# Post-LN trunk on one core: sigmoids ahead of the tap copies, and normalised rows kept in natural order

## The chip, the cores and the metric

The kernel runs on one core of a Trainium2 chip. The metric is the device time of one launch in microseconds (us). TensorE (PE in the rows) does the matrix products, VectorE (DVE) and ScalarE (ACT) the elementwise work, GpSimd (POOL) some small products and the release of weight buffers; SyncE (SP) issues the weight transfers.

## The reference

All float32, one sequence of 256 tokens, model width 1024, two layers. Layer 0 mixes with a convolution, layer 1 with attention, and each is followed by the same kind of mixture of 16 experts:

```
mod = c_act @ w_ada[l] + b_ada[l]              # sh1, sc1, g1, sh2, sc2, g2
h = x * (1 + sc1) + sh1
layer 0:  u = h @ w_pw1 + b_pw1;  u = u[:, :D] * sigmoid(u[:, D:])
          y = causal depthwise conv of 31 taps over u, + b_dw
          y = silu(layer_norm(y)) @ w_pw2 + b_pw2
layer 1:  q, k, v from h and x; forget-gate attention; y = o @ w_o
x = layer_norm(ALPHA * x + (1 + g1) * y)
h = x * (1 + sc2) + sh2
y = grouped top-2 mixture of 16 experts: (silu(h @ w_gate[e]) * (h @ w_up[e])) @ w_down[e]
x = layer_norm(ALPHA * x + (1 + g2) * y)
```

## The kernel before, in words

The kernel is written engine by engine; order on each engine is the order of the code, and semaphores tie the engines together. SyncE streams 234 weight tiles of 2 MB through a ring of 8 buffers (9 in the expert stages, the ninth in `work`). A tile can be issued only when the tile that last used its buffer has been read by TensorE; in the expert stages GpSimd counts TensorE's finished halves and frees the buffers.

**Opening.** TensorE multiplies the first modulation weights (`ada_load`, L826), turns x (`turn_h`, L886), makes columns of the modulation vector (`columns`, L862), turns 36 small rows of constants into columns (L1091), turns the layer-norm gains (L1095), and then does `w_pw1` in eight steps f = 0 to 7 (L1118). Ahead of step 2 it spreads the convolution's taps (L1106). ScalarE copies the constants (L692), the gains (L694) and the taps (L698, L699), and after that takes the sigmoid of each step (L707). VectorE multiplies (L1575) and runs the taps of five of the eight channel groups (L1587, L1592) in a hand-written order, `DVE_STEPS`. The other three groups are convolved by TensorE (L1136, L1147) with stacks of taps that GpSimd makes (L523), two buffers for three stacks. The mean over channels (L1161) waits for all eight.

**Expert stages.** Tokens are packed in blocks of 32 slots; an expert takes one to three blocks here. For each block, `hidden_of` multiplies gate and up (L1002), gathers the next block's rows from `hs` (`sum_x`, L981: eight matmuls that stream `hs`, four of them side by side in column tiles), turns the product (L1013) and the gathered rows (L993). `result_of` adds the last block's output (L1030) and multiplies down (L1002). The slots of the gathered rows go from TensorE to ScalarE (L652), back (L993), and through VectorE (L1506, L1508) to the next block. Of an expert with several blocks all `hidden_of` come first, and its gate and up tiles are freed by the last of them.

**Between them.** `close_sublayer` does the post-norm on VectorE; the normalised rows go to `hs`, one half written by VectorE (L1389), the other by ScalarE (L642). Both write `hs` in a permuted order of features (`chunks`, `by_chunk`: feature (h, p, k) to place (h, k, p)), so that TensorE's turning and gather read runs without gaps. `keep_x` (L1351) later scales and shifts these rows into `xs`, reading and writing in that permuted view.

In a trace a float32 matmul stands twice (two weight loads, two matmul records).

Of the kernel before, what the change touches and what calls it, by code (L numbers as in the profile page):

```python
# [9 lines left out]
ALU = mybir.AluOpType  # L10
ACT = mybir.ActivationFunctionType
# [11 lines left out]
def trunk_kernel(nc, x, c, w_ada, b_ada, ln_mix_g, ln_mix_b, ln_ffn_g, ln_ffn_b,  # L23
# [92 lines left out]
    with ctx:  # L116
# [270 lines left out]
        def by_chunk(a):  # L387
            return a.rearrange("s (h p k) -> s h k p", h=2, k=KH)

        def chunks(tile, t):  # L390
            return tile[:, t, :].rearrange("s (h k p) -> s h k p", h=2, k=KH)

        def stacks(i):
            tile = hs[:, :, :].rearrange("p t d -> p (t d)")
            return tile[:, (i % 2) * D:(i % 2 + 1) * D].rearrange("p (g m c) -> p g m c", g=4, c=32)
# [65 lines left out]
        def _(pool):  # L461
# [97 lines left out]
            pool.wait_ge(spread_used, SPREADS0)  # L559
            for r, w in enumerate((ln_mix_g, ln_mix_b, ln_ffn_g, ln_ffn_b)):  # L560
                pool.dma_start(lnrows[32 * r:32 * r + 1, :], w[1:2, :]).then_inc(rows_in[1], 16)
            pool.wait_ge(col_copied, 4)
            affine(OF_FFN1, MIX_G + 1, MIX_B + 1, (6, 0), (5, 1))
            pass_tiles_on(1)

# [2 lines left out]
        def _(act):  # L568
# [49 lines left out]
            def layer_norm_root(groups=None):  # L618

                l, of_moe = divmod(norms[0] // TT, 2)  # L620
                if of_moe:
                    act.wait_ge(sums_done, STRIPS * (l + 1))
                else:
                    act.wait_ge(y_ready, l + 1)
                for t in range(TT):
                    if of_moe:
                        if STRIPS == 4:
                            y, dst = PS[:, 0:STRIPS, QUART * t:QUART * (t + 1)], hs[:, t, :].rearrange("p (b n) -> p b n", b=STRIPS)
                        else:
                            y, dst = PS[:, 2 * t:2 * t + 2, :].rearrange("p b n -> p (b n)"), hs[:, t, :]  # L630
                    else:
                        y, dst = PS[:, 2 * t:2 * t + 2, :].rearrange("p b n -> p (b n)"), hs[:, t, :]
                    act.activation(dst, y, ACT.Copy).then_inc(y_read, 1)
                if groups is not None:
                    copy_cols(7, groups)
                for t in range(TT):
                    act.wait_ge(ln_var, norms[0] + 1)
                    act.activation(rstd[:, t:t + 1], mv[:, t, 1:2], ACT.Sqrt, bias=eps[:, 0:1]).then_inc(ln_sd, 1)
                    norms[0] += 1
                if norms[0] < 2 * TT * DEPTH:  # L640
                    act.wait_ge(shift_ready, norms[0] // TT)
                    act.activation(chunks(hs, 1), by_chunk(xs[:, 1, :]), ACT.Identity, bias=negm[:, 0:1],  # L642
                                   scale=rstd[:, 1:2]).then_inc(n_half, 1)

            def moe(l):
# [28 lines left out]
                for e in range(E):  # L674
# [4 lines left out]
                    with act.Fori(0, blocks) as j:  # L679
# [11 lines left out]
            act.wait_ge(cols_turned, 1)  # L691
            act.activation(colv[:, :, :], PS[:, 6, 0:KD * 40].rearrange("p (k r) -> p k r", r=40)[:, :, 0:NROWS],  # L692
                           ACT.Copy).then_inc(cols_copied, 1)
            act.activation(lncol[:, :, :], PS[:, 6, 384:384 + 8 * KD].rearrange("p (k r) -> p k r", r=8),  # L694
                           ACT.Copy).then_inc(lncol_copied, 1)
            act.wait_ge(taps_spread, 1)
            spread4 = PS[:, 7, 0:4 * 64].rearrange("p (g k m) -> p g k m", g=4, k=KD)
            act.activation(taps4[:, :, :, 0:FOURS - 1], spread4[:, :, :, 0:FOURS - 1], ACT.Copy).then_inc(taps_copied, 1)  # L698
            act.activation(taps4[0:96, :, :, FOURS - 1:FOURS], spread4[0:96, :, :, FOURS - 1:FOURS],  # L699
                           ACT.Copy).then_inc(taps_copied, 1)  # L700
            act.wait_ge(cols_copied, 1)

            for f in range(KD):
                act.wait_ge(u_mm, f + 1)
                if f >= 2:
                    act.wait_ge(u_ready, f - 1)
                act.activation(SG[:, f % 2, :], PS[:, f, SEQ:2 * SEQ], ACT.Sigmoid,  # L707
                               bias=colv[:, f, ROW_BB:ROW_BB + 1]).then_inc(sig_ready, 1)

            def take_shifted(n):  # L710
                act.wait_ge(u_shifted, n + 1)
# [27 lines left out]
            moe(0)  # L739
            layer_norm_root((3, 4))  # L740
            copy_hT(acol[:, OF_KV, 0, :], acol[:, OF_KV, 1, :], 2)
            for b in range(4):
                act.wait_ge(k_done, 1)
                act.activation(KT[:, 2 * b:2 * b + 2, :], PS[:, b, :].rearrange("p (k t) -> p k t", k=2),
                               ACT.Copy).then_inc(k_copied, 1)
# [43 lines left out]
                if 1 <= i <= PAIRS:  # L789
                    take_pT(i - 1)  # L790
            layer_norm_root()
            copy_cols(7, (5, 6))
            copy_hT(acol[:, OF_FFN1, 0, :], acol[:, OF_FFN1, 1, :], 4)
            moe(1)
            layer_norm_root()
# [7 lines left out]
        def _(pe):  # L803
# [87 lines left out]
            def turn_n(norms):  # L891
                pe.wait_ge(h_ready, norms)
                pe.wait_ge(n_half, norms)
                turn_h(lambda t, k: hs[:, t, k * P:(k + 1) * P])

            def h_there():
                pe.wait_ge(hT_copied, 4 * hs_turned[0])
# [42 lines left out]
            def moe(index, l):  # L940
# [35 lines left out]
                def sum_x(n):  # L976

                    pe.wait_ge(G_built, n + l)
                    for t in range(TT):
                        for q in range(STRIPS):  # L980
                            last = pe.matmul(X_ps[SLOTS * q:SLOTS * (q + 1), :], G[:, t, :],  # L981
                                             hs[:, t, q * QUART:(q + 1) * QUART], start=(t == 0),
                                             stop=(t == TT - 1), tile_position=(0, SLOTS * q),
                                             skip_group_check=True)
                            if t == q == 0:
                                behind(last)
                    last.then_inc(X_summed, 1)
# [100 lines left out]
            columns(5, ((modv[0], 0),))  # L1088
            pe.wait_ge(colrows_in, COLROWS)
            for k in range(KD):  # L1090
                pe.transpose(PS[:, 6, k * 40:k * 40 + NROWS], colrows[0:NROWS, k * P:(k + 1) * P],  # L1091
                             ident[0:NROWS, 0:NROWS])
            pe.wait_ge(lnr_in, 16 * 4)
            for k in range(KD):
                last = pe.matmul(PS[:, 6, 384 + 8 * k:392 + 8 * k], by_chunk(brow[32:40, :])[:, k // KH, k % KH, :],  # L1095
                                 ident[32:40, 32:40], start=True, stop=True, tile_position=(32, 0), skip_group_check=True)
            last.then_inc(cols_turned, 1)
            h_there()
            for f in range(KD):
                if f == 2:  # L1100
                    pe.wait_ge(cols_copied, 1)
                    pe.wait_ge(lncol_copied, 1)
                    for q in range(4):
                        for s in range(4):
                            of_shift = colv[:, :, s:TAPS:4]
                            last = pe.matmul(PS[32 * s:32 * s + 32, 7, 64 * q:64 * (q + 1)].rearrange("p (k m) -> p k m", k=KD)[:, :, 0:of_shift.shape[2]],  # L1106
                                             ident[:, 32 * q:32 * q + 32], of_shift, start=True, stop=True,
                                             tile_position=(0, 32 * s), skip_group_check=True)
                    last.then_inc(taps_spread, 1)
                if f == 7:  # L1110
                    pe.wait_ge(taps_copied, 2)
                for g in range(2):
                    for j in range(4):
                        if f == g == 0:
# [77 lines left out]

            def ffn_rows():
                pe.wait_ge(ada_added, 6)
                spread_ln(2, 6)
                spread_ln(3, 4)

            project_T(L_WK, 0, k_done, between=(ffn_rows,))
# [101 lines left out]
            spread_mod(modv[1], 2, 4)  # L1300
            ada(L_ADA1_G2, 6)
            pe.wait_ge(ada_added, 7)
            columns(7, ((modv[1], 1), (modv[1], 2)))
            turn_n(3)
            moe(L_MOE1, 1)
            spread_mod(modv[1], 5, 4)
# [5 lines left out]
        def _(dve):  # L1312
# [34 lines left out]
            def with_row(bank, dst, src, op, done=None):  # L1347

                row = spread_banks(bank)
                for t in range(TT):  # L1350
                    last = dve.tensor_tensor(dst(t), src(t), row if done is not None else by_chunk(row), op)  # L1351
                    if done is not None:
                        last.then_inc(done, 1)
                if done is None:
                    last.then_inc(spread_used, 1)
                    dve.wait_ge(spread_used, spreads[0])

            def keep_x(banks):

                x_of = lambda t: by_chunk(xs[:, t, :])  # L1360
                with_row(banks[0], x_of, lambda t: chunks(hs, t), ALU.mult)
                with_row(banks[1], x_of, x_of, ALU.add)

            def close_sublayer(ada_next=None, done=None):
# [21 lines left out]
                if done is None:  # L1386
                    dve.scalar_tensor_tensor(out=negm[:, 0:1], in0=mv[:, 1, 0:1], scalar=-1.0, in1=rstd[:, 1:2],
                                             op0=ALU.mult, op1=ALU.mult).then_inc(shift_ready, 1)
                    dve.tensor_scalar(chunks(hs, 0), by_chunk(xs[:, 0, :]), mv[:, 0, 0:1], rstd[:, 0:1],  # L1389
                                      ALU.subtract, ALU.mult).then_inc(h_ready, 1)  # L1390
                    if ada_next is not None:
                        add_ada(*ada_next, 6)
                    return
# [308 lines left out]
```

## Time and profile before

| | us |
|---|---|
| median of 3 runs | 1414.67 |
| lowest, highest | 1411.3, 1419.48 |
| the profiled execution, its own time | 1419.15 |
| its span, first to last instruction | 1417.4 |
| TensorE busy in it (matmuls) | 1126.7 |
| VectorE, ScalarE, GpSimd busy | 413.5, 188.2, 30.4 |

The profile is of one execution. Busy shares are averages over stages with different limits; what bounds a stage is read from the chain of waits and from the stage's own windows.

### The profile page before, as it was taken

What the parts mean: (1) busy time and instruction counts of PE and PEld (TensorE: products, weight loads), DVE (VectorE), ACT (ScalarE), POOL (GpSimd) and SP (SyncE); (2) the same over time, 40 slices, a digit from 0 to 9 for tenths busy, and PEclk for the clock granted to TensorE, in tenths of its full rate; (3) what the DMA queues carried; (4) which work ended last, traced back from release to release, by engine and by line L of the source; (5) the groups of instructions that cost most, each with busy time, mean ns of one, the idle gap of its engine ahead of it and who ended that gap; (6) DMA issues with size and microseconds to landing.
All of it is one profiled execution on the core that took longest, in us unless ns stands there. A gap on an engine that the chain in (4) does not pass through costs nothing.

```text
span 1417.4 us, 30700 instructions
## 1 busy us (share of the span) xinstructions
PE 1126.7 (79%) x13016; PEld 652.4 (46%) x13016; DVE 413.5 (29%) x1320; ACT 188.2 (13%) x446; POOL 30.4 (2%) x67
## 2 busy tenths in 40 slices
PE   3898998666999559855999989786699996796666
PEld 1684443333555225422574774443256662453333
DVE  0099237111333112211331340551123231131115
ACT  0011221000111001100110330220011110010001
POOL 3012000000000000000000000000000000000000
PEclk9799989888999889988999999688899998899887
DMA  9808859999999999999994031879999799999980
GB/s 373 375 5 358 374 230 424 424 424 427 425 396 424 424 424 427 424 425 424 416 412 170 28 120 60 356 295 424 424 425 403 307 412 425 426 424 423 426 351 30
DMA packets 49298, 494.73 MB, mean 349 GB/s; under 512 B 4239, under 2 KB 4255, under 8 KB 9004
## 3 DMA queue, kind: packets, MB, share of 16 engines
q1 hardware_dynamic: 48176, 490.75, 83.0%
q10 hardware_dynamic: 700, 2.36, 0.4%
q8 instruction: 77, 1.26, 0.4%
q0 software_dynamic: 320, 0.16, 0.1%
q14 instruction: 25, 0.20, 0.0%
HBM read 492.20 MB, written 1.05 MB: 348 GB/s over the span
## 4 chain that ended last, share of the span: by engine, by line
PE 47%; DMA 39%; DVE 10%; ACT 2%; issue 1%; SPq 0%; DVEq 0%; POOLq 0%
PE PS L1002 22%; DMA ring<-in_w_up_dram 21%; DMA ring<-in_w_gate_dram 15%; PE PS L909 6%; DVE work L1592 5%; DMA ring<-in_w_pw_dram 3%; PE PS L1030 2%; PE PS L1222 2%; PE PS L981 2%; PE PS L826 2%; PE PS L927 2%; PE PS L993 1%; PE PS L1269 1%; PE PS L1118 1%; ACT work L652 1%
## 5 line engine op out<-in xcount | busy, mean ns | idle before, releaser
L1002 PE MATMUL PS<-ring,work 128*32 128x256 f32 x8064 | 523.8, 415 | 178.6 <-DMA ring<-in_w_gate_dram 79.0
L1002 PEld LDWEIGHTS PS<-ring,work 128*32 128x32 f32 x8064 | 279.1, 118 | 404.5 <-issue 126.8
L1518 DVE TENSOR_TENSOR work<-work,PS 128x256 f32<-128x256 f32 x47 | 19.8, 421 | 558.9 <-PE PS L1002 558.0
L909 PE MATMUL PS<-ring,work 128*128 128x512 f32 x192 | 83.1, 593 | 0.5 <-ACT work L778 0.5
L1002 PE MATMUL PS<-work 128*32 128x256 f32 x960 | 60.8, 395 | 23.4 <-DMA work<-in_w_down_dram 12.2
L826 PE MATMUL PS<-ring,cact 128*32 128x512 f32 x448 | 60.8, 696 | 22.6 <-DMA ring<-in_w_ada_dram 22.6
L1592 DVE SCALAR_TENSOR_TENSOR work<-work,colv 128x256 f32<-128x256 f32 x150 | 64.8, 488 | 1.2
L981 PE MATMUL PS<-hs,work 128*32 128x256 f32 x784 | 56.9, 410 | 9.7 <-DVE work L1486 8.8
L652 ACT ACTIVATE work<-PS 128x256 f32<-128x256 f32 x49 | 18.8, 383 | 323.0 <-PE PS L981 323.0
L1118 PE MATMUL PS<-work,ring 128*128 128x256 f32 x256 | 59.6, 397 | 2.5 <-DMA ring<-in_w_pw_dram 2.5
L1030 PE MATMUL PS<-work 32*128 32x256 f32 x784 | 56.1, 400 | 3.0 <-ACT work L666 1.0
L909 PEld LDWEIGHTS PS<-ring,work 128*128 128x128 f32 x192 | 36.3, 190 | 46.1 <-issue 45.3
L1118 PEld LDWEIGHTS PS<-work,ring 128*128 128x128 f32 x256 | 51.0, 200 | 10.6 <-DMA ring<-in_w_pw_dram 2.9
L656 ACT ACTIVATE work<-PS 128x256 f32<-128x256 f32 x47 | 18.0, 383 | 276.0 <-PE PS L1002 276.0
L1002 PEld LDWEIGHTS PS<-work 128*32 128x32 f32 x960 | 32.0, 113 | 49.2 <-DMA work<-in_w_up_dram 15.3
L1495 DVE TENSOR_SCALAR work<-slots,late,share 128x128 f32<-128x128 f32 x196 | 54.3, 340 | 0.6 <-DVE xs L1351 0.5
L666 ACT ACTIVATE work<-PS 128x256 f32<-128x256 f32 x47 | 18.0, 383 | 244.8 <-PE PS L1002 244.8
L981 PEld LDWEIGHTS PS<-hs,work 128*32 128x32 f32 x784 | 28.9, 121 | 31.8 <-DVE work L1486 11.7
L826 PEld LDWEIGHTS PS<-ring,cact 128*32 128x32 f32 x448 | 14.7, 122 | 61.2 <-issue 47.4
L1030 PEld LDWEIGHTS PS<-work 32*128 32x128 f32 x784 | 35.4, 184 | 14.0 <-ACT work L666 7.6
L1506 DVE TENSOR_TENSOR work<-PS,acol 128x256 f32<-128x256 f32 x49 | 20.8, 424 | 70.8 <-PE PS L993 70.8
L1527 DVE COPY work<-PS 128x256 f32<-128x256 f32 x47 | 20.0, 425 | 64.0 <-PE PS L1030 64.0
(239 smaller groups left out, 878.8 us busy)
## 6 DMA issues: line engine op xcount, KB each, us to landing
ring<-in_w_gate_dram SPq DMA_DIRECT2D x64, 2048.0 KB, 31.1
ring<-in_w_up_dram SPq DMA_DIRECT2D x54, 2048.0 KB, 30.9
ring<-in_w_down_dram SPq DMA_DIRECT2D x54, 2048.0 KB, 32.3
ring<-in_w_ada_dram SPq DMA_DIRECT2D x24, 2048.0 KB, 17.4
work<-in_w_up_dram SPq DMA_DIRECT2D x10, 2048.0 KB, 29.7
work<-in_w_down_dram SPq DMA_DIRECT2D x10, 2048.0 KB, 28.1
ring<-in_w_pw_dram SPq DMA_DIRECT2D x6, 2048.0 KB, 39.7
ring<-in_w_ada_kv_dram SPq DMA_DIRECT2D x4, 2048.0 KB, 10.5
```

The lines of the kernel that those rows point to most:

```text
L652: act.activation(Xg, X_ps, ACT.Copy).then_inc(X_copied, 1)
L826: last = pe.matmul(PS[32 * q:32 * q + 32, bank, :], cact[:, k:k + 1].to_broadcast([P, 32]), quarter(index + j, kk, 2)[:, q * BANK:(q + 1) ...
L909: last = pe.matmul(PS[:, banks + 2 * t + q, :], rows[:, k, t * P:(t + 1) * P], quarter(index + h, kk, KH)[:, q * BANK:(q + 1) * BANK], sta ...
L927: last = pe.matmul(PS[:, banks + f // 2, (f % 2) * SEQ:(f % 2 + 1) * SEQ], quarter(index + h, kk, KH)[:, f * P:(f + 1) * P], hT[:, k, :], ...
L981: last = pe.matmul(X_ps[SLOTS * q:SLOTS * (q + 1), :], G[:, t, :], hs[:, t, q * QUART:(q + 1) * QUART], start=(t == 0), stop=(t == TT - 1) ...
L1002: last = pe.matmul(dst[SLOTS * s:SLOTS * (s + 1), :], rows[:, cc, SLOTS * q:SLOTS * (q + 1)], quarter(load + h, kk, KH)[:, QUART * s:QUART ...
L1030: last = pe.matmul(sums(t, s), GWT[SLOTS * s:SLOTS * (s + 1), t * P:(t + 1) * P], yb[SLOTS * s:SLOTS * (s + 1), :], start=False, stop=(clo ...
L1118: last = pe.matmul(PS[:, f, g * SEQ:(g + 1) * SEQ], quarter(L_PW1 + j, kk, 2)[:, g * D + f * P:g * D + (f + 1) * P], hT[:, k, :], start=(k ...
L1222: last = pe.matmul(PS[:, (i + 1) % 2, SEQ:2 * SEQ], quarter(L_WQ + k // KH, k % KH, KH)[:, i * P:(i + 1) * P], hT[:, k, :], start=(k == 0) ...
L1495: last = dve.tensor_scalar(GW[i][:, t, :, :], every, late[i][:, t:t + 1], share[i][:, t:t + 1], ALU.is_equal, ALU.mult)
L1506: dve.tensor_tensor(to, XT_ps.rearrange("p (c q s) -> p c q s", c=NC, q=STRIPS), over[0], ALU.mult).then_inc(XT_begun, 1)
L1592: ins = dve.scalar_tensor_tensor(out=CV[:, fc, :], in0=U[:, fc, j:j + SEQ], scalar=colv[:, fc, j:j + 1], in1=CV[:, fc, :], op0=ALU.mult, o ...
```

## The change

Three things are changed. (1) In the opening ScalarE takes the sigmoids of steps 0 and 1 first and copies taps and gains after them; TensorE turns the gains inside step 2 instead of ahead of step 0. (2) `hs` holds the normalised rows in the order of the features. The producers and `keep_x` read and write without gaps; TensorE's turning and the gather now read every fourth element (16 bytes apart). (3) The columns of one third of layer 1's modulation are made in the stage after the first experts (`ffn_rows`), not ahead of the second experts.

```
-                    act.activation(chunks(hs, 1), by_chunk(xs[:, 1, :]), ACT.Identity, bias=negm[:, 0:1],
+                    act.activation(hs[:, 1, :], xs[:, 1, :], ACT.Identity, bias=negm[:, 0:1],
                                    scale=rstd[:, 1:2]).then_inc(n_half, 1)
...
+            def copy_taps():
+                act.wait_ge(taps_spread, 1)
+                spread4 = PS[:, 7, 0:4 * 64].rearrange("p (g k m) -> p g k m", g=4, k=KD)
+                act.activation(taps4[:, :, :, 0:FOURS - 1], spread4[:, :, :, 0:FOURS - 1], ACT.Copy).then_inc(taps_copied, 1)
+                act.activation(taps4[0:96, :, :, FOURS - 1:FOURS], spread4[0:96, :, :, FOURS - 1:FOURS],
+                               ACT.Copy).then_inc(taps_copied, 1)
+                act.activation(lncol[:, :, :], PS[:, 6, 384:384 + 8 * KD].rearrange("p (k r) -> p k r", r=8),
+                               ACT.Copy).then_inc(lncol_copied, 1)
...
             for f in range(KD):
...
                 act.activation(SG[:, f % 2, :], PS[:, f, SEQ:2 * SEQ], ACT.Sigmoid,
                                bias=colv[:, f, ROW_BB:ROW_BB + 1]).then_inc(sig_ready, 1)
+                if f == 1:
+                    copy_taps()
...
-                turn_h(lambda t, k: hs[:, t, k * P:(k + 1) * P])
+                turn_h(lambda t, k: by_chunk(hs[:, t, :])[:, k // KH, k % KH, :])
...
                             last = pe.matmul(X_ps[SLOTS * q:SLOTS * (q + 1), :], G[:, t, :],
-                                             hs[:, t, q * QUART:(q + 1) * QUART], start=(t == 0),
+                                             by_chunk(hs[:, t, :])[:, q // 2, NC * (q % 2):NC * (q % 2 + 1), :], start=(t == 0),
...
                 if f == 2:
                     pe.wait_ge(cols_copied, 1)
-                    pe.wait_ge(lncol_copied, 1)
+                    pe.wait_ge(lnr_in, 16 * 4)
+                    for k in range(KD):
+                        pe.matmul(PS[:, 6, 384 + 8 * k:392 + 8 * k], by_chunk(brow[32:40, :])[:, k // KH, k % KH, :],
+                                  ident[32:40, 32:40], start=True, stop=True, tile_position=(32, 0),
+                                  skip_group_check=True)
...
-                if f == 7:
-                    pe.wait_ge(taps_copied, 2)
+                if f == 6:
+                    pe.wait_ge(lncol_copied, 1)
...
             def ffn_rows():
                 pe.wait_ge(ada_added, 6)
+                columns(4, ((modv[1], 1),))
                 spread_ln(2, 6)
+                pe.wait_ge(col_copied, 4)
                 spread_ln(3, 4)
...
-            columns(7, ((modv[1], 1), (modv[1], 2)))
+            columns(7, ((modv[1], 2),))
...
-                x_of = lambda t: by_chunk(xs[:, t, :])
-                with_row(banks[0], x_of, lambda t: chunks(hs, t), ALU.mult)
+                x_of = lambda t: xs[:, t, :]
+                with_row(banks[0], x_of, lambda t: hs[:, t, :], ALU.mult)
...
-                    dve.tensor_scalar(chunks(hs, 0), by_chunk(xs[:, 0, :]), mv[:, 0, 0:1], rstd[:, 0:1],
+                    dve.tensor_scalar(hs[:, 0, :], xs[:, 0, :], mv[:, 0, 0:1], rstd[:, 0:1],
```

How it moves instructions, on TensorE in the opening, from the columns (L862, L865 after the change) through the second step of `w_pw1`. Line numbers of the changed kernel are 3 to 5 higher for the same code. Before:

```order
L862 MATMUL PS<-ident,modv 128x4 x4
L1091 MATMUL PS<-ident,work 128x36 x8
L1095 MATMUL PS<-ident,work 128x8 x8
L1118 MATMUL PS<-work,ring 128x256 x32
L1106 MATMUL PS<-colv,ident 32x64 x3
```

and after:

```order
L865 MATMUL PS<-ident,modv 128x4 x4
L1094 MATMUL PS<-ident,work 128x36 x8
L1121 MATMUL PS<-work,ring 128x256 x32
L1103 MATMUL PS<-ident,work 128x8 x8
L1109 MATMUL PS<-colv,ident 32x64 x3
```

The eight small matmuls on the gains (L1095, now L1103) have moved from ahead of steps 0 and 1 to behind them.

On ScalarE at the same place, from the copy of the constants to the sigmoids. Before:

```order
L692 ACTIVATE colv<-PS 128x288 [waits cols_turned]
L694 ACTIVATE lncol<-PS 128x64
L698 ACTIVATE work<-PS 128x32x7 [waits taps_spread]
L699 ACTIVATE work<-PS 96x32
L707 ACT_TABLE_LOAD [waits u_mm]
L707 ACTIVATE work<-PS,colv 128x256 [waits cols_copied]
L707 ACTIVATE work<-PS,colv 128x256 [waits u_mm]
```

and after:

```order
L689 ACTIVATE colv<-PS 128x288 [waits cols_turned]
L707 ACT_TABLE_LOAD [waits u_mm]
L707 ACTIVATE work<-PS,colv 128x256 [waits cols_copied]
L707 ACTIVATE work<-PS,colv 128x256 [waits u_mm]
L695 ACTIVATE work<-PS 128x32x7 [waits taps_spread]
L696 ACTIVATE work<-PS 96x32
L698 ACTIVATE lncol<-PS 128x64
```

The first two sigmoids no longer stand behind a copy that waits for the taps to be spread.

On TensorE in the stage between the experts, around `ffn_rows` (L927, now L930, is the key projection). Before:

```order
L886 MATMUL PS<-ident,hs 128x128 x16
L927 MATMUL PS<-work,ring 128x256 x32
L851 MATMUL PS<-lnrows,ones 128x512 x4
L927 MATMUL PS<-work,ring 128x256 x32
L909 MATMUL PS<-ring,work 128x512 x32
```

and after:

```order
L889 MATMUL PS<-ident,hs 128x128 x16
L930 MATMUL PS<-work,ring 128x256 x32
L865 MATMUL PS<-ident,modv 128x4 x4
L854 MATMUL PS<-lnrows,ones 128x512 x4
L930 MATMUL PS<-work,ring 128x256 x32
```

Four small matmuls (L865) have come in between the halves of the key projection; as many are gone ahead of the second experts.

## Rows read from the trace of the kernel before

**Rows 1.** The page: DMA share in 40 slices, and the chain by engine.

```profile
DMA  9808859999999999999994031879999799999980
PE 47%; DMA 39%; DVE 10%; ACT 2%; issue 1%; SPq 0%; DVEq 0%; POOLq 0%
```

**Rows 2.** The chain of waits in the opening: start us, us, what.

```profile
56.66 13.17 PE PS L1118 x52
69.82 1.12 PE PS L1106 x26
...
143.85 3.73 PE PS L1161 x16
```

**Rows 3.** Instructions in order of time, opening: start, us, engine, line, idle before.

```profile
45.59 3.89 PE L1095 MATMUL PS<-ident,work 8*128 8x8 f32 x16 [3.46 <-DMA work<-in_ln_ffn_b_dram]
...
78.03 0.47 ACT L707 ACTIVATE work<-PS,colv 128x256 f32<-128x256 f32 x1 [4.45 <-PE PS L1118]
...
87.90 0.47 DVE L1575 SCALAR_TENSOR_TENSOR work<-PS,colv,work 128x256 f32<-128x256 f32 x1
...
127.00 8.18 POOL L523 TENSOR_TENSOR hs<-lane,work 128x256 f32<-128x256 f32 x4 [50.39 <-PE PS L1147]
...
135.24 5.29 PE L1147 MATMUL PS<-work,hs 128*32 128x256 f32 x64 [3.06 <-POOL hs L523]
...
140.68 0.47 ACT L719 ACTIVATE work<-PS,colv 128x256 f32<-128x256 f32 x1 [7.66 <-PE PS L1147]
```

**Rows 4.** The chain of waits: small matmuls with stepped and gapless weights, and their neighbours.

```profile
152.37 7.00 PE PS L826 x64
...
193.10 3.83 PE PS L862 x16
196.93 8.55 PE PS L826 x64
...
210.36 1.04 PE PS L953 x8
...
898.25 3.90 PE PS L862 x16
```

**Rows 5.** The tap spread of the opening: its matmuls' ns (min/median/max), first and last start.

```profile
L1106 PE MATMUL PS<-colv,ident x32: 266/300/304, 69.8 to 70.6; 128*32 128x64 f32 x24, 128*32 128x56 f32 x8
```

**Rows 6.** The chain of waits: gathers of the expert stages.

```profile
346.62 1.07 PE PS L981 x16
...
390.84 0.91 PE PS L981 x16
...
676.57 1.63 PE PS L981 x16
...
1030.76 1.71 PE PS L981 x16
...
1125.40 0.90 PE PS L981 x16
...
1384.54 0.90 PE PS L981 x16
```

**Rows 7.** Windows: length, busy per engine, TensorE clock, DMA share, GB/s.

```profile
390.00:396.00 6.00, 4.95 (x80) 2.75 (x76) 2.26 (x9) 0.77 (x2) 0.00 (x0) 1.00 0.80 341
396.00:402.00 6.00, 6.00 (x106) 3.44 (x98) 0.42 (x1) 0.72 (x2) 0.00 (x0) 1.00 0.89 336
...
1110.00:1116.00 6.00, 6.00 (x116) 4.19 (x108) 0.42 (x1) 0.38 (x1) 0.00 (x0) 1.00 0.37 158
1116.00:1122.00 6.00, 4.78 (x79) 3.26 (x79) 1.83 (x8) 0.77 (x2) 0.00 (x0) 1.00 0.22 44
...
1140.00:1146.00 6.00, 6.00 (x116) 3.96 (x112) 2.24 (x11) 0.38 (x1) 0.00 (x0) 1.00 0.91 328
```

**Rows 8.** Instructions on the rows by tile: ns min/median/max, first and last start.

```profile
L1370 DVE TENSOR_TENSOR hs<-hs,PS x8: 1211/1217/1221, 193.2 to 1400.7; 128x1024 f32<-128x1024 f32 x8
...
L1351 DVE TENSOR_TENSOR xs<-hs,PS x6: 2006/2019/2035, 227.2 to 928.3; 128x1024 f32<-128x1024 f32 x6
L1389 DVE TENSOR_SCALAR hs<-xs,mv,rstd x3: 1190/1245/1255, 201.5 to 896.4; 128x1024 f32<-128x1024 f32 x3
L642 ACT ACTIVATE hs<-xs,negm,rstd x3: 2227/2313/2328, 201.6 to 896.5; 128x1024 f32<-128x1024 f32 x3
L1395 DVE TENSOR_SCALAR xs<-xs,mv,rstd x2: 804/808/811, 1407.8 to 1408.6; 128x1024 f32<-128x1024 f32 x2
```

More of the change, by code:

```diff
@@ L388, in by_chunk @@
             return a.rearrange("s (h p k) -> s h k p", h=2, k=KH)
-        def chunks(tile, t):
-            return tile[:, t, :].rearrange("s (h k p) -> s h k p", h=2, k=KH)
         def stacks(i):
@@ L561, in _ @@
                 pool.dma_start(lnrows[32 * r:32 * r + 1, :], w[1:2, :]).then_inc(rows_in[1], 16)
-            pool.wait_ge(col_copied, 4)
+            pool.wait_ge(col_copied, 5)
             affine(OF_FFN1, MIX_G + 1, MIX_B + 1, (6, 0), (5, 1))
@@ L693, in _ @@
                            ACT.Copy).then_inc(cols_copied, 1)
[L694 to L700, printed above, removed]
+            def copy_taps():
[6 more added lines that the diff above has]
+                               ACT.Copy).then_inc(lncol_copied, 1)
             act.wait_ge(cols_copied, 1)
@@ L741, in _ @@
             copy_hT(acol[:, OF_KV, 0, :], acol[:, OF_KV, 1, :], 2)
+            copy_cols(4, (5,))
             for b in range(4):
@@ L791, in _ @@
             layer_norm_root()
-            copy_cols(7, (5, 6))
+            copy_cols(7, (6,))
             copy_hT(acol[:, OF_FFN1, 0, :], acol[:, OF_FFN1, 1, :], 4)
@@ L1090, in _ @@
             for k in range(KD):
[L1091 to L1096, printed above, removed]
+                last = pe.transpose(PS[:, 6, k * 40:k * 40 + NROWS], colrows[0:NROWS, k * P:(k + 1) * P],
+                                    ident[0:NROWS, 0:NROWS])
             last.then_inc(cols_turned, 1)
@@ L1350, in with_row @@
                 for t in range(TT):
-                    last = dve.tensor_tensor(dst(t), src(t), row if done is not None else by_chunk(row), op)
+                    last = dve.tensor_tensor(dst(t), src(t), row, op)
                     if done is not None:
```

## The prediction

> **What bounds the kernel now.** The page's slices come first [rows 1]: the weight stream is full for most of the time, with holes near the opening, in the attention stage and at the very end. The chain of waits says TensorE 47% and DMA 39%, so an expert stage is sometimes the one, sometimes the other. What decides is whether TensorE, while it works off experts with two or three blocks, still frees buffers in time. Windows of 6 us show where it does not [rows 7]: the stream has 0.20 + 0.11 of 6 us idle at 390 to 402 (1.9 us), and 0.63 + 0.78 of 6 us at 1110 to 1122 (8.5 us), the last hole ending at 1146. In these windows TensorE is busy throughout at the full clock. There, TensorE time is kernel time: a tile that is freed later lands later, and the stream behind it, which is full, moves with it. Elsewhere in the expert stages TensorE waits for weights and a slower TensorE costs nothing, until the last expert, whose final work follows the last transfer.
>
> In the opening, the chain runs through step 0 and 1 of `w_pw1` and the tap spread, then through VectorE's taps, to the mean at 143.85 [rows 2].
>
> **The change, part by part.**
>
> *The gather.* It ran 0.91 us in the full clock: sixteen records, four rounds of four side by side, so some 0.216 us for a round of 256 columns plus a little [rows 6]. It now reads every fourth float. No gather of before does that. The nearest row is the tap spread: its moving operand is also read four floats apart, also four column tiles side by side. It starts its 32 records within 0.8 us (69.8 to 70.6) [rows 5], eight rounds of at most 64 columns, seven intervals: 0.115 to 0.12 us a round, some 1.85 ns a column, where the gather's round gives 0.84. The low end is that this row shows only the time in which such short matmuls can be launched, and that the step costs nothing. What speaks against the low end is the weight side. The columns (L862) load 128 weights four floats apart, and take 3.83 us for 16, 0.239 us each, 1.87 ns a column; L953 loads 128 gapless ones in 1.04 us for 8, 0.130 us [rows 4]. Two different readers give the same 1.85 to 1.87 ns a column for a step of four floats. I take 1.87: a round of 256 is 0.48 us, a gather 4 x 0.48 + 0.05 = 1.97 us, 1.06 more. At half clock a gather's rounds are 0.43 already (1.71 and 1.63 us are gathers partly at that clock [rows 6]), so there it costs 0.2 to 0.3.
>
> The rows put the step at 1.85 ns a column and the gather's column at 0.84. The Trainium skill says under "SBUF — State Buffer", section "Door 1: The DMA port swizzle", that SBUF is read in lines of 16 bytes, that accesses in the same line run at full bandwidth and that each crossing to a new line pays; a step of four floats crosses at every element. By that rule this change is on the wrong side for TensorE, which the weight loads [rows 4] agree with; without it the sum would be the low end, no cost.
>
> How many count: first experts, before the hole at 390 to 402: the gathers at 346.6, 356.7, 366.6 and 390.8 (the first and the last in [rows 6]). One partly slow: 0.85 + 3 x 1.06 = 4.0. Those after it lie ahead of a full stream again and I count them as covered. The last expert has two blocks, gathers at 676.6 (slow, 0.3) and 687.2: 1.3. Second experts, from 1030.8 to the last hole: eight gathers, 1030.76 (slow, 0.2) to 1125.40 [rows 6]: 0.2 + 7 x 1.06 = 7.6. The last two, to 1384.54: 2.1. Sum **+15.0**.
>
> *The opening.* ScalarE's first sigmoid no longer waits for the tap spread, and VectorE can start some 10 us earlier than with step 2. But it then meets TensorE's pace. Step 2's sigmoid was at 78.03, VectorE took it only at 87.90 [rows 3]: it was behind by 9.4. The eight gain matmuls (3.89 us for 16 records [rows 3]) lay in the idle time before the last `w_pw1` tile, which lands at 56.66 [rows 2]; now they lie on TensorE's path, and push step 2 and all later ones by 3.8. Such a stretch of tiny matmuls is followed by a slow clock: the 64 records of L826 took 8.55 us behind L862, 7.00 elsewhere [rows 4]. With the tap spread the stretch here is 4.9 us, so I add 1.5. Step 2's sigmoid is then at 78.03 + 5.3, VectorE's product at 83.8, 4.1 earlier than 87.90; its taps end at some 139.7. TensorE's own groups are later by 5.3. Of these the third started at 135.24 after 3.06 us of waiting for GpSimd, whose four products took 8.18 [rows 3] beside a VectorE without gaps. VectorE's gapless part is now over before GpSimd starts (132.3), so it takes about 3 us and TensorE does not wait: third group from 135.24 - 3.06 + 5.3 = 137.5, 3.6 us long (5.29 held a slow clock after the wait), copied by ScalarE at 141.2 and ready at 141.8. The mean starts at 141.9 instead of 143.85: **-2.0**. What is late next is thus TensorE's group, no longer VectorE. If the clock stays full, -3.5; if GpSimd stays at 8.18, +3. The rest up to the first expert tiles follows on TensorE, and the full stream behind it moves with it.
>
> *Rows in natural order.* VectorE's write drops from 1.245 to about 0.81 us, ScalarE's from 2.31 to about 1.1, each `keep_x` operation from 2.02 to 1.22 [rows 8]. Cover: after both first norms TensorE is still at L826 when they end, so nothing is gained. At the second experts VectorE's 0.44 is on the path (-0.4), ScalarE's half is over before the columns are. `keep_x` (four operations, 3.2 us) comes after the first block's rows; in both expert stages the weight stream is full behind it, and in the third use TensorE is in the key projection. Turning 16 squares by steps of four costs TensorE at most a few tenths. **-0.4**.
>
> *The moved columns.* Half of 3.90 us [rows 4], 1.95, leaves the path ahead of the second experts, and comes onto it in the key projection, where TensorE is the bound too. Zero, but the stretch in `ffn_rows` is now 3.9 us of tiny or one-row matmuls, and a slow clock behind it costs 1.5 as above; the place it left was slow already. **+1.5** at most; I take 1.2.
>
> Sum: 15.0 - 2.0 - 0.4 + 1.2 = +13.8. The profiled execution took 1419.15 us, 4.5 above the median of the runs shown; so it becomes 1433, and the median 1414.67 + 13.8 = 1428.5.
>
> **The rivals.**
>
> *The gather's step is free* (the launch floor explains [rows 5]). Then -2.0 - 0.4 + 1.2, 1413.5: no change. Against it stand the weight loads. Chance 0.12.
>
> *The clock falls behind each slow gather.* A stretched gather and the 1.8 us round trip behind it make 3.8 us in which TensorE does little, once a block. The rows show the clock fall after such stretches of small matmuls [rows 4], but never after the gathers of before at 390 to 402 or 1110 to 1122 [rows 7]. If it falls, each of the 15 blocks on the path loses another 1.5: +22, 1450. Chance 0.07.
>
> *More of the gathers count.* The three behind the hole at 402 (up to 429.7) are not covered, +3.2, and four streams of stepped reads disturb each other: up to 1440. Part of the forecast's case.
>
> *Faster.* The opening passes on more than I give: no slow clock, GpSimd quick and the gain tiles' matmuls hidden, so that the mean starts at 137; -7, with the free gather and `keep_x` on the path of the second experts (-3.2): 1404. It decides only if the gather's step costs less than 0.2 us. Chance 0.04.
>
> **How the numbers follow.** The forecast's case has 0.77, its own range 1421 to 1440: below, if half of the gathers' excess is covered by loads already queued (-7); above, the rival of more gathers with the slow ends. About 0.5%, 7 us, is what a measurement of this kernel can tell from no change. Slower by over that, above 1421.7: 0.73 of the forecast's case and the clock's 0.07, 0.80. No change: 0.12 and a slim part of the forecast's, 0.16. Faster 0.04. The range is 1416 to 1441.
>
> **What would show it.** L981's successor at 1.9 to 2.0 us a gather (0.9 before) and its records half a microsecond apart; the holes of the stream in both expert stages wider by 4 and 8 us; the clock 1.0 in them. The mean of the opening at about 142, released by ScalarE's copy of the third group, GpSimd's last stack at some 3 us. `keep_x` near 1.2 us an operation and nothing earlier for it. The prediction is wrong if the gather stays at 0.9 us, or if the holes do not grow though it doubles.

## The result, and the profile after

| | before | after |
|---|---|---|
| median of 7 runs each, us | 1414.23 | 1424.98 |
| lowest, highest | 1411.3, 1419.48 | 1421.01, 1428.67 |
| the profiled execution, own time / span | 1419.15 / 1417.4 | 1422.84 / 1421.1 |
| TensorE, VectorE, ScalarE, GpSimd busy | 1126.7, 413.5, 188.2, 30.4 | 1161.7, 401.6, 185.2, 27.9 |

The changed kernel is slower, by a ratio of 1.0073 [1.0052, 1.0094], +10.3 us [7.4, 13.3]. The two profiled executions differ by only 3.7 us, and executions of one kernel differ by several us, so the size comes from the timed ratio and the traces say where it lies.

In this pair of traces the expert stages hardly differ in length. The first and the last gather on the chain of each are, before:

```profile
224.33 1.11 PE PS L981 x16
...
687.19 0.91 PE PS L981 x16
...
922.50 1.98 PE PS L981 x16
```

The last one of the second stage starts at 1384.54 [rows 6]. From first to last that is 462.9 us for the first experts and 462.0 for the second; after the change (rows below) it is 463.3 and 463.9. One pair of executions doesn't show the 10 us; the traces of all the kernels together do, as told under the experiments.

The gather's group, and some of its pieces in the chain of waits (start us, us, what), after:

```profile
L984 PE MATMUL PS<-hs,work x784: 610/631/669, 225.9 to 1388.5; 128*32 128x256 f32 x196
```

```profile
225.88 2.05 PE PS L984 x16
...
391.99 1.85 PE PS L984 x16
...
689.17 1.85 PE PS L984 x16
...
923.36 2.06 PE PS L984 x16
...
1030.38 1.81 PE PS L984 x16
...
1387.28 1.84 PE PS L984 x16
```

A gather took 0.90 to 0.91 us [rows 6] and now takes 1.85. At 1030.38, where the clock before had been partly low (1.71 [rows 6]), it takes 1.81. There are 49 (784 records, 16 each). TensorE's busy time grew by 35 us in all, that of the gathers by 41.6 (56.9 to 98.5), and the kernel by 10.

Windows of the changed kernel over the holes of the stream; the last columns are TensorE's clock, the DMA share and GB/s:

```profile
390.00:396.00 6.00, 4.96 (x68) 2.19 (x60) 1.57 (x6) 0.77 (x2) 0.00 (x0) 1.00 0.83 352
396.00:402.00 6.00, 6.00 (x116) 3.60 (x112) 0.68 (x4) 0.38 (x1) 0.00 (x0) 1.00 0.57 183
...
1110.00:1116.00 6.00, 4.77 (x76) 3.01 (x72) 1.83 (x8) 0.77 (x2) 0.00 (x0) 1.00 0.83 355
1116.00:1122.00 6.00, 6.00 (x90) 3.41 (x82) 0.42 (x1) 0.69 (x2) 0.00 (x0) 1.00 0.00 0
1122.00:1128.00 6.00, 4.77 (x83) 3.37 (x86) 1.83 (x8) 0.84 (x3) 0.00 (x0) 1.00 0.25 52
```

At 390 to 402 the stream was idle for 1.9 us [rows 7] and is now idle for 3.6 (0.17 + 0.43 of 6). The hole of the second stage, where 0.22 was the lowest share of the windows shown [rows 7], now has a window at 0.00. The clock is 1.00 in all five. Summed over all 6 us windows of a stage (length times one minus the share, and nothing where the share is above 1), the stream is idle like this:

| stream idle, us | first experts, 252 to 648 | second, 1002 to 1362 |
|---|---|---|
| before | 2.8 | 11.8 |
| after | 6.5 | 18.6 |

Of the 6.8 us more in the second stage, 2.5 lie in one window, 1080 to 1086, whose share went from 0.81 to 0.40; the rest lies around 1110 to 1128 and at 1146.

The opening in the chain of waits, after:

```profile
56.11 14.38 PE PS L1121 x52
70.48 3.82 PE PS L1103 x16
75.38 43.32 PE PS L1121 x192
...
138.43 0.41 ACT work L716
...
138.98 3.75 PE PS L1150 x64
...
142.76 0.48 ACT work L721
...
143.29 3.73 PE PS L1164 x16
```

and in the order of time:

```profile
84.71 0.48 DVE L1580 SCALAR_TENSOR_TENSOR work<-PS,colv,work 128x256 f32<-128x256 f32 x1 [5.59 <-ACT work L707]
...
133.18 3.00 POOL L520 TENSOR_TENSOR hs<-lane,work 128x256 f32<-128x256 f32 x4 [49.57 <-PE PS L1150]
```

Step 2's product is at 84.71 (87.90 [rows 3]). The mean starts at 143.29 (143.85 [rows 2]) and waits for TensorE's third group (L1150, then its copy L721) instead of VectorE's taps. GpSimd's four products for the last stack take 3.00 us (8.18 [rows 3]).

By tile, the rows in natural order (ns min/median/max, first and last start):

```profile
L1356 DVE TENSOR_TENSOR xs<-hs,PS x6: 1211/1212/1222, 229.7 to 928.3; 128x1024 f32<-128x1024 f32 x6
L1394 DVE TENSOR_SCALAR hs<-xs,mv,rstd x3: 806/806/808, 199.6 to 901.3; 128x1024 f32<-128x1024 f32 x3
L639 ACT ACTIVATE hs<-xs,negm,rstd x3: 1240/1241/1242, 199.7 to 901.5; 128x1024 f32<-128x1024 f32 x3
L889 PEld LDWEIGHTS PS<-ident,hs x64: 195/211/382, 203.6 to 907.6; 128*128 128x128 f32 x64
```

All three elementwise operations are gapless and quicker by 0.81, 0.44 and 1.07 us [rows 8]. The stepped weights of the turning (L889) load in 211 ns, where L886 before had 140.

### The profile page after: what moved, and what is told of

It is laid out like the page before. It is cut to its first block, busy times and chain, and to the rows that moved or that the text cites. A ratio compares the mean times of both kernels' runs of the same rounds, so it can differ in the third digit from the quotient of the medians.

```text
span 1421.1 us, 30701 instructions
## 1 busy us (share of the span) xinstructions
PE 1161.7 (82%) x13016; PEld 654.9 (46%) x13016; DVE 401.6 (28%) x1320; ACT 185.2 (13%) x447; POOL 27.9 (2%) x67
## 4 chain that ended last, share of the span: by engine, by line
PE 55%; DMA 37%; DVE 5%; ACT 2%; issue 1%; SPq 0%; DVEq 0%; POOLq 0%
PE PS L1005 23%; DMA ring<-in_w_up_dram 19%; DMA ring<-in_w_gate_dram 14%; PE PS L912 6%; PE PS L984 4%; PE PS L1121 4%; DMA ring<-in_w_pw_dram 3%; PE PS L829 3%; PE PS L1033 3%; PE PS L930 2%; PE PS L1227 2%; PE PS L996 1%; PE PS L1274 1%; ACT work L649 1%; PE PS L865 1%
## 5 line engine op out<-in xcount | busy, mean ns | idle before, releaser
L1005 PE MATMUL PS<-ring,work 128*32 128x256 f32 x8064 | 512.4, 409 | 162.9 <-DMA ring<-in_w_gate_dram 77.3
L984 PE MATMUL PS<-hs,work 128*32 128x256 f32 x784 | 98.5, 629 | 6.7 <-DVE work L1491 5.7
L829 PE MATMUL PS<-ring,cact 128*32 128x512 f32 x448 | 64.1, 728 | 20.7 <-DMA ring<-in_w_ada_dram 20.7
L1121 PE MATMUL PS<-work,ring 128*128 128x256 f32 x256 | 64.0, 415 | 7.8 <-DMA ring<-in_w_pw_dram 6.2
L1121 PEld LDWEIGHTS PS<-work,ring 128*128 128x128 f32 x256 | 52.9, 209 | 18.4 <-DMA ring<-in_w_pw_dram 8.5
L984 PEld LDWEIGHTS PS<-hs,work 128*32 128x32 f32 x784 | 30.4, 127 | 46.3 <-issue 32.1
```

Of the source, the lines that this page charges most:

```text
L829: last = pe.matmul(PS[32 * q:32 * q + 32, bank, :], cact[:, k:k + 1].to_broadcast([P, 32]), quarter(index + j, kk, 2)[:, q * BANK:(q + 1) ...
L1005: last = pe.matmul(dst[SLOTS * s:SLOTS * (s + 1), :], rows[:, cc, SLOTS * q:SLOTS * (q + 1)], quarter(load + h, kk, KH)[:, QUART * s:QUART ...
L1121: last = pe.matmul(PS[:, f, g * SEQ:(g + 1) * SEQ], quarter(L_PW1 + j, kk, 2)[:, g * D + f * P:g * D + (f + 1) * P], hT[:, k, :], start=(k ...
```

## Experiments

The theory: the gather is longer, TensorE frees the experts' buffers later, and the stream has wider holes. The rivals: the way in which `hs` is read disturbs something else; the clock; the opening or the columns carry the loss.

**One part at a time.** `open_only` is the kernel before with part (1) of the change, `order_only` with part (2), `cols_only` with part (3), as in the diff ahead of the prediction.

> The kernel before with the opening's part alone (sigmoids 0 and 1 ahead of the tap copies, the gains turned inside step 2). My theory: this part is worth little, -2 us at most, because TensorE's own conv groups, pushed by the gains' matmuls, take over from VectorE as the last to be ready; time 1411 to 1415, the mean (L1161's successor) at 142 to 143.5. Rival: the opening brings VectorE's whole lead of 5 us or more, time below 1409.

> The kernel before with the natural order of hs alone (gapless writes and keep_x, stepped turning and gather). My theory: the gather's stepped read carries nearly all of the loss: each gather 0.94 us longer (1.85 against 0.91), some +9 to +12 us in all, 1423 to 1427. Rival: the moved columns and slow clock stretches in the middle carry it; then this kernel is within 4 us of before.

> The kernel before with the moved columns alone (half of the columns made in ffn_rows instead of ahead of the second experts). My theory: the work moved is the same (1.95 us) and the stretch in the key projection drops the clock, so +1 to +4 us, 1415 to 1418. Rival: the columns leave the critical path and it gains 2 us.

| | median, us | ratio to before |
|---|---|---|
| `open_only` | 1412.27 | 0.9993 [0.9974, 1.0013] |
| `order_only` | 1430.65 | 1.0133 [1.0112, 1.0153] |
| `cols_only` | 1413.12 | 1.0006 [0.9987, 1.0024] |

The loss comes with the natural order; neither of the other parts alone differs from before by more than its interval. `order_only` lost more than was expected of it (1423 to 1427 us), and `cols_only` was expected to lose 1 to 4 us. `open_only`'s mean starts at 143.40. `cols_only` shows two things that cancel. Its chain of waits, in the key projection and ahead of the second experts:

```profile
731.40 1.65 PE PS L863 x8
733.05 2.27 PE PS L852 x8
735.32 15.70 PE PS L928 x64
...
897.62 2.03 PE PS L863 x8
...
904.25 1.11 PE PS L946 x16
905.96 1.33 PE PS L954 x8
...
913.59 1.32 issue
```

The same places of the kernel before:

```profile
731.31 1.92 PE PS L851 x8
733.24 14.01 PE PS L927 x64
...
906.76 1.98 PE PS L945 x16
909.33 1.87 PE PS L953 x8
...
917.51 1.32 issue
```

From the start of the key projection (717.32, before 717.23) to its end it takes 33.70 us against 30.02, +3.7: the columns, and 1.69 for a clock that is lower behind them. From the columns to the issue gap ahead of the first block it takes 15.97 us (897.62 to 913.59) against 19.26 (898.25 [rows 4] to 917.51), -3.3: four matmuls fewer (1.87), and L945 and L953 quicker by 0.87 and 0.54. The granted clock differs in both places. Windows of `cols_only`:

```profile
735.30:751.00 15.70, 15.70 (x66) 13.54 (x66) 7.44 (x4) 0.00 (x0) 2.00 (x4) 0.89 0.65 262
903.20:907.30 4.10, 2.42 (x26) 1.75 (x26) 1.41 (x3) 1.83 (x3) 0.00 (x0) 0.91 1.05 446
```

and of the kernel before:

```profile
733.20:747.20 14.00, 14.00 (x67) 12.35 (x66) 7.82 (x4) 0.00 (x0) 2.00 (x4) 1.00 0.89 359
904.00:911.00 7.00, 5.27 (x32) 3.55 (x30) 2.41 (x5) 2.91 (x5) 0.00 (x0) 0.50 1.03 438
```

The clock fell from 1.00 to 0.89 in the one place and rose from 0.50 to 0.91 in the other, there for the 4.1 us of the window only; the 5.2 us behind it are at 0.50 again. Both effects repeat: the second half of the key projection takes 15.7 to 15.9 us in all five kernels with the moved columns and 14.0 in the eight others, and the 16 records of L945 take 1.11 us in the five and 1.98 in the eight. In the changed kernel the key projection takes 5.3 us more than before, as its L854 stands at 3.76 us there.

**Is it the gather's length, or its way of reading?** `gather_twice` leaves `hs` permuted and gapless, as before, and issues the gather's eight matmuls twice. `gapless_gather` is the changed kernel with this one line undone:

```
-    by_chunk(hs[:, t, :])[:, q // 2, NC * (q % 2):NC * (q % 2 + 1), :], ...
+    hs[:, t, q * QUART:(q + 1) * QUART], ...
```

> The kernel before whose gather issues its eight matmuls twice, the second time over the first, so every gather is about 0.9 us longer and nothing else is changed, routing included. My theory: it loses what the natural order alone lost, +14 to +20 us (1428 to 1434), because the length of the gather is the cause. Rival: the natural order loses by something else (stepped turning, other writers, readers in each other's way); then this kernel loses clearly less, under +8 us.

> The changed kernel whose gather reads hs without gaps, so the rows that reach the experts have their features in another order than the weights (that part of the computation is changed; the routing of the second experts may shift by it). My theory: the gather is back at 0.91 us, the stream's idle share around 396 to 408 is again near 2 us where it was 4, and the first expert stage ends 3 to 5 us earlier against its start than in the changed kernel. Rival: the gather's length is not what makes the holes, and the first stage takes as long as in the changed kernel.

The gathers' groups in the two kernels:

```profile
L982 PE MATMUL PS<-hs,work x1568: 378/379/637, 226.7 to 1398.8; 128*32 128x256 f32 x196
```

```profile
L984 PE MATMUL PS<-hs,work x768: 379/379/636, 222.6 to 1369.3; 128*32 128x256 f32 x192
```

`gather_twice` took 1431.84 us, 1.012 [1.0086, 1.0155]: with nothing stepped, the loss is that of `order_only`, and its holes (5.5 and 18.3) are those of the changed kernel. So a longer gather suffices to make the loss. `gapless_gather` took 1402.16 us, 0.992 [0.9897, 0.9943], with a first hole of 3.5 us. It has 768 records, one block fewer in the second stage, because other features reach the router there, so its total isn't comparable; its first stage is, and there the hole is nearly that of before. The stage's length is a miss: it was expected 3 to 5 us shorter than the changed kernel's and is 1.0 shorter (462.3 against 463.3 from first to last gather), as the changed kernel's trace is the shortest of those with long gathers (below).

**Which step costs?** `step_of_2` and `step_of_8` are the changed kernel with the gather reading every second and every eighth float of `hs`. Of each there is one execution, and their blocks differ in the second stage, so the gather and the first stage are read.

> The changed kernel with the gather reading every second float instead of every fourth (the rows that reach the experts then have their features in another order, so that part of the computation is changed). If what counts is that a new line of 16 bytes is crossed at each element, two reads fall in each line, and the gather is nearer to 0.91 us than to 1.85. If any gap costs (the turning of the product, two floats apart, loads its weights in 206 ns against 140), it stays at 1.85.

> The changed kernel with the gather reading every eighth float (features reach the experts in another order, that part of the computation is changed). If one read per line of 16 bytes is the limit, a step of eight floats costs what a step of four costs, 1.85 us a gather. If the cost grows with the distance, it is above 2.2 us.

```profile
L984 PE MATMUL PS<-hs,work x768: 385/388/634, 221.2 to 1364.5; 128*32 128x256 f32 x192
```

```profile
L984 PE MATMUL PS<-hs,work x752: 619/639/648, 221.3 to 1369.9; 128*32 128x256 f32 x188
```

A step of two floats costs 9 ns a record, of four 252, of eight 260, and the gather takes 0.95, 1.85 and 1.88 us. The holes of the first stage follow: 3.5 us at a step of two, 6.5 at four (the changed kernel) and 6.6 at eight. So between four and eight floats the distance doesn't count, and the cost sets in between a step of 8 bytes and one of 16. The Trainium skill, "SBUF — State Buffer", section "Door 1: The DMA port swizzle", has lines of 16 bytes, with two hits in a line needed for full bandwidth. The rows agree with that: two floats of a line (388 ns) and one (631 and 639). They don't tell it from a plain limit on the step somewhere above 8 bytes; a step of three floats, which would, wasn't run.

**The opening, with the gains where they were.** `early_gains` is the kernel before with ScalarE's new order, and the gains' eight matmuls left ahead of step 0, where TensorE waits for weights anyway:

```
                 if f == 2:
                     pe.wait_ge(cols_copied, 1)
-                    pe.wait_ge(lncol_copied, 1)
...
-                if f == 7:
-                    pe.wait_ge(taps_copied, 2)
+                if f == 6:
+                    pe.wait_ge(lncol_copied, 1)
```

> The kernel before with the sigmoids ahead of the tap copies, and the gains' small matmuls left ahead of step 0 on TensorE. My theory: the opening's part brings nothing because those matmuls lie on TensorE's path; here the projection ends at 112 and not 118, the third group of the convolution is over by 138, and the mean starts at 138 to 139 where it was at 143.4: 5 us faster than the opening's part alone, 1406 to 1410. Rival: VectorE's taps end the opening whatever TensorE does, and the mean stays above 141.

It took 1407.82 us, 0.995 [0.993, 0.997]. In its chain of waits VectorE's taps are again what the mean waits for:

```profile
118.31 7.14 DVE work L1596 x18
136.84 3.73 PE PS L1165 x16
```

The mean is 7.0 us earlier than before, and the kernel 7 us faster (4 to 10 by the interval): the opening's gain passes on about one to one. Single traces support the 7.0: the mean starts at 141.1 to 144.8 in the four kernels with the opening of before, at 142.2 to 143.4 in the six with the moved gains, and at 136.3 to 136.8 in the three with this opening. What the moved gains cost is seen in TensorE's clock behind them, in a window of the changed kernel:

```profile
75.40:79.00 3.60, 3.60 (x9) 2.87 (x10) 3.60 (x10) 0.55 (x3) 2.94 (x1) 0.53 0.02 5
```

and of `early_gains`:

```profile
75.40:79.00 3.60, 3.60 (x18) 3.19 (x17) 3.60 (x8) 0.47 (x1) 1.72 (x3) 1.00 0.01 2
```

Moved out of the idle time, the gains' matmuls cost twice: their own 3.8 us, and a slow clock behind them. The 192 records of steps 2 to 7 take 43.0 to 43.4 us in the six kernels that have the gains in step 2, and 41.7 in each of the seven others. A cost ahead of them isn't shown: the first 52 records behind the last tile's landing take 13.4 to 14.4 us in the six and 11.5 to 14.5 in the seven.

**Both, and a layout for both readers.** `open_and_order` is the changed kernel without the moved columns. `early_and_order` is the natural order with the opening of `early_gains`. `pairs` is `early_gains` with `hs` in an order in which TensorE reads every second float and the elementwise engines write and read runs of two:

```
+        def kept(tile, t, h):
+            return tile[:, t, HALF * h:HALF * (h + 1)].rearrange("s (a p c) -> s a p c", a=2, c=NC)
+        def pairs(a, h):
+            return a[:, HALF * h:HALF * (h + 1)].rearrange("s (p a c) -> s a p c", a=2, c=NC)
+        def quarters(t, q):
+            return hs[:, t, QUART * q:QUART * (q + 1)].rearrange("s (p c) -> s c p", c=NC)
...
-                                             hs[:, t, q * QUART:(q + 1) * QUART], start=(t == 0),
+                                             quarters(t, q), start=(t == 0),
```

> The changed kernel without the moved columns (opening's part and natural order). My theory: the columns cost about nothing, so this lies at 1424 to 1430, between the natural order alone (1430.65) and the whole change (1424.98). Rival: the columns bring the 6 us by which the whole change is ahead of the natural order alone; then this is at 1430 or above.

> The natural order with the opening of early_gains. My theory: the parts add up: natural order 1.0133, early_gains 0.995, so 1.008, 1425 to 1429 us, and the holes of the weight stream are as wide as in the changed kernel (6.5 and 18 us). Rival: an earlier start of the experts' stream lets it queue ahead and hides part of the longer gathers; then it is below 1.005.

> The kernel before with the opening of early_gains and a third layout of hs: pairs of features stay together, so the gather and the turning read every second float, and the writers and keep_x handle runs of two (each of their operations split in two halves, keep_x's second one without gaps). My theory: the gather stays at 0.91 to 0.95 us as with the step of two, keep_x's operations fall from 2.02 us to 1.25 to 1.4, and the time is that of early_gains or up to 3 us less (1404 to 1409), as keep_x lies on the path only at the second experts. Rival: two runs of two still cost the writers what single floats cost (2.0 us), and with the split operations it is no better than early_gains or worse.

| | median, us | ratio to before | stream idle, us |
|---|---|---|---|
| `open_and_order` | 1426.57 | 1.0087 [1.0057, 1.0116] | 6.5, 18.4 |
| `early_and_order` | 1420.3 | 1.0048 [1.0028, 1.0069] | 6.2, 19.7 |
| `pairs` | 1405.5 | 0.9944 [0.9925, 0.9962] | 2.9, 12.8 |

In `pairs`, 1.9 of the 12.8 us lie at 1356 to 1362, where its stream is already ending.

The lengths of the expert stages, from first to last gather on the chain, one trace of each kernel: the first stage, the same in all, takes 457.2 to 462.9 us in the seven with a gather of 0.90 to 0.95 us (mean 460.8) and 463.3 to 468.2 in the six with a longer one (466.5). The second takes 461.5 to 462.1 us (461.7) in the five short and 463.9 to 469.2 (466.3) in the five long ones that have 49 gathers. The means differ by 5.7 and 4.6 us, together 10.3, the size of the timed loss.

The groups of `pairs`: gather, first operation of `keep_x`, and the two writers.

```profile
L994 PE MATMUL PS<-hs,work x784: 385/388/636, 220.1 to 1369.9; 128*32 128x256 f32 x196
```

```profile
L1375 DVE TENSOR_TENSOR xs<-hs,PS x12: 677/680/689, 223.0 to 913.7; 128x512 f32<-128x512 f32 x12
...
L1406 DVE TENSOR_SCALAR hs<-xs,mv,rstd x6: 539/540/547, 193.1 to 882.5; 128x512 f32<-128x512 f32 x6
L649 ACT ACTIVATE hs<-xs,negm,rstd x6: 836/856/882, 193.2 to 882.9; 128x512 f32<-128x512 f32 x6
```

`pairs` keeps the quick gather, and `keep_x` drops from 2.02 to 1.36 us (two of 0.68). It beats both kernels, but its interval overlaps that of `early_gains`, so the layout itself has earned nothing that these runs can tell. That fits the prediction's claim that VectorE's and ScalarE's time on these rows is covered.

## Why the prediction was right, and where its terms missed

Forecast 1428.5 us and slower, +13.8; measured 1424.98, within its range, and +10.3 [7.4, 13.3] by the ratio. By its steps:

- **What bounds the kernel.** Right. The loss appears as wider holes of the stream behind blocks where TensorE is the bound: +3.7 and +6.8 us in the two stages, forecast 4 and 8. `gather_twice` makes the same holes without any stepped reading. One reading was loose: in two of the four windows of [rows 7] TensorE is busy for 4.95 and 4.78 of 6 us, not throughout. The rest is the round trip of the gathered rows over ScalarE and VectorE, which a longer gather pushes back too.
- **The gather.** The mechanism was right and the price too high. I took 0.48 us a round, from the weight loads' 1.87 ns a column; a gather of 1.85 us less the small remainder of 0.05 has rounds of 0.45. The excess is 0.94 us, not 1.06. With it the same count of gathers gives 0.85 + 3 x 0.94, 0.3 + 0.94, 0.2 + 7 x 0.94 and 2 x 0.94, together 13.6 instead of 15.0. Over all 49 gathers TensorE was busy for 41.6 us more, and the kernel lost 10: most of it lies where TensorE waits for weights.
- **The clock behind slow gathers.** The rival is refuted: 1.00 in all windows over the holes.
- **The opening.** Forecast -2.0; the mean moved by 0.56 us in the trace, and `open_only` measured 1.0 us less than before with an interval (-3.7 to +1.8) that holds both. This is the step with the misses. The steps of `w_pw1` end at 118.7 instead of 112.5, +6.2 and not +5.3: the gains' 3.8 and the slow clock behind them (1.7) are as forecast, and the first 52 records took 14.38 us instead of 13.17 [rows 2], 0.5 us of it made up by a tile that landed earlier. Whether the move of the gains did that isn't shown, as these records vary as much in kernels that leave the gains in place. And the third group didn't start at 137.5 but at 138.98, released by a copy of ScalarE (L716, ended at 138.84), the shifted inputs of that group, not by GpSimd. That GpSimd would be quick (3.00 us) and that TensorE's group takes VectorE's place were right. `early_gains` shows the price of the term by itself: without the moved gains the mean starts at 136.84, and 7 us are gained instead of about 1. The case of an opening that starts at 137 had been put among the rivals at a small chance; it needs the gains' matmuls hidden, and the change does the contrary.
- **Natural order.** `keep_x` 1.21 us (forecast 1.22), VectorE's write 0.81 (0.81), ScalarE's 1.24 (1.1). The second block's gather of the second experts starts 12.16 us behind the first (923.36 to 935.52), 15.59 before (922.50 to 938.09), and nothing came of it, since the stream is full behind it.
- **The moved columns.** Forecast +1.2, measured +0.8 with an interval of -1.8 to +3.4. The step that failed is "the place it left was slow already": in the key projection it costs 3.7, more than thought, and ahead of the second experts the clock comes back with half the columns gone (0.50 to 0.91), which gives 3.3.
- **The sum.** With the measured terms in place of the forecast ones it is 13.6 - 0.6 - 0.4 + 0.4 = 13.0, at the upper end of what was measured. The price of a gather explains 1.4 us of the forecast's 3.5 too many, the opening goes the other way, and where the rest went isn't known; that the time fell so well inside the range is owed to the range's width as well.

What stays open: one of the parts doesn't add up. `order_only` lost 1.0133, `open_and_order` 1.0087, the whole change 1.0073, though the opening alone gave 0.9993 and the columns 1.0006. `early_and_order` was expected at 1425 to 1429 us (1.0133 x 0.995 = 1.0082) and measured 1.0048, where its rival had it. The rival's mechanism, an earlier stream that hides part of the gathers, isn't seen: the holes are 6.2 and 19.7 us, no narrower. With the natural order at what `open_and_order` gives (1.0087 / 0.9993 = 1.0094) the product is 1.0044, and this part adds up. So it is `order_only` that stands out. It rests on 4 executions; its own profiled execution took 1424.9 us, the other three 1429.99 to 1432.94, and its holes (6.7 and 17.8 us) are those of the whole change. Whether it is really some 6 us slower than the whole change, and if so by what, these runs don't settle.

## What to carry to other kernels

Ask of each layout who reads it where time counts: here a gapless layout for VectorE and ScalarE saved 3.2 us in each `keep_x`, which was covered, and cost 0.94 us in a gather at full clock, 41.6 us in 49 of them, a quarter of which wasn't covered. An engine far from fully busy is still the bound in the stretches in which it frees the stream's buffers, and what it costs there is read as stream idle time in windows. Small matmuls belong into TensorE's idle time ahead of a wait for weights; moved out of it they cost their time, and here a slow clock behind them.

## What the runs showed of the hardware that was not expected

- A moving operand of float32 read with a step of two floats is nearly free (388 ns a record against 379), with four or eight it costs the same (631 and 639). The weight side differs: in the kernel before, the weights of L1013, which turn the product and are read every second float, load in 206 ns where gapless ones of the same size (L1020) load in 140, and every fourth float costs hardly more (211, L889 after the change).
- VectorE and ScalarE pay for the step as well: 2.02 and 1.21 us for the same 1024 elements with and without it on VectorE, 2.31 and 1.24 on ScalarE [rows 8]. Runs of two recover most: 1.36 and 1.71 (two of 0.68, two of 0.856).
- A few matmuls with four columns each are worth a clock level: taking four of eight away ahead of the second experts moved the granted clock of the next 4 us from 0.50 to 0.91 (`cols_only`). The 16 records there take 1.11 us in all five kernels with the moved columns and 1.98 in the eight others.
